# The last residual of a hybrid backbone layer, added to y by the transfers

### What does this kernel compute?

```
x = x + gate1 * rmsnorm(mix, post1)
h = rmsnorm(x, pre2) * (1.0 + scale2) + shift2
f = jnp.square(jax.nn.relu(h @ w1)) @ w2
x = x + gate2 * rmsnorm(f, post2)
```

### What does the change do?

SyncE stores each part of X1 to y in one transfer when all 16 chunks of it are made. At the end VectorE computes FT * g2p * RV in one instruction, in place of a product and a second instruction that added X1. GpSimd, after its last weight load, issues the 32 transfers of FT to y, which add to what is in y; they wait until the store of X1 has landed.

```diff
@@ sp_ffn
         for p in range(2):
-            for c in range(16):
-                e.wait_ge(sem('ft'), 16 * p + c + 1)
-                e.dma_start(yv[:, c, opart(p)], FT[:, c, opart(p)]).then_inc(sem('ys'), 16)
-        e.wait_ge(sem('ys'), 512)
+            e.wait_ge(sem('x1d'), 16 * p + 16)
+            e.dma_start(yv[:, :, opart(p)], X1[:, :, opart(p)]).then_inc(sem('ys%d' % p), 16)
+        e.wait_ge(sem('ya'), 512)
@@ pool_ffn, after the weight loads
+        yv = y.rearrange("(k p) n -> p k n", p=128)
+        for p in range(2):
+            e.wait_ge(sem('ys%d' % p), 16)
+            for c in range(16):
+                e.wait_ge(sem('ft'), 16 * p + c + 1)
+                e.dma_start(yv[:, c, opart(p)], FT[:, c, opart(p)], accum_op=ALU.add).then_inc(sem('ya'), 16)
@@ dve_ffn, last_part(c, p)
-            e.tensor_tensor(FT[:, c, opart(p)], FT[:, c, opart(p)], RV[p][:], ALU.mult).then_inc(sem('ftn'), 1)
-            e.scalar_tensor_tensor(FT[:, c, opart(p)], FT[:, c, opart(p)], g2p[:, c, p:p + 1], X1[:, c, opart(p)], ALU.mult, ALU.add
-                                   )._wait_ge(sem('ftn'), 16 * p + c + 1).then_inc(sem('ft'), 1)
+            e.scalar_tensor_tensor(FT[:, c, opart(p)], FT[:, c, opart(p)], g2p[:, c, p:p + 1], RV[p][:], ALU.mult, ALU.mult
+                                   ).then_inc(sem('ft'), 1)
```

### What did one profiled run look like?

How to read it: one execution, slowest core, us unless ns; L and a number is a source line. 1 busy time by engine, 2 the same in 40 slices (tenths; PEclk the granted TensorE clock), 3 DMA queues, 4 the chain that set the end, 5 groups by cost and what they waited for, 6 DMA issues and landing times.

```text
span 2417.8 us, 39995 instructions; the slowest of 8 cores (2407.9 to 2417.8 us)
## 1 busy us (share of the span) xinstructions
PE 1943.8 (80%) x12660; PEld 1220.4 (50%) x12660; DVE 1148.0 (47%) x3089; ACT 874.8 (36%) x2078; POOL 388.0 (16%) x632
## 2 busy tenths in 40 slices
PE   2246887887878787878888895596799999999993
PEld 0133555655565555556654442244366565665662
DVE  2415657575756666656657768634421111211106
ACT  1124646564655556564633433224311000111000
POOL 0111312222222223222210000011011101101000
PEclk8568868595959586877968995599999999999997
DMA  8983454536354544444454431299477555555552
GB/s 234 150 137 55 70 75 57 91 48 100 49 89 60 78 65 74 74 74 66 74 84 62 71 54 35 58 192 156 79 123 122 106 101 101 104 101 100 99 100 107
DMA packets 109527, 222.10 MB, mean 92 GB/s; under 512 B 9584, under 2 KB 62064, under 8 KB 109328
## 3 DMA queue, kind: packets, MB, share of 16 engines
q0 software_dynamic: 46224, 167.99, 43.1%
q1 hardware_dynamic: 63104, 51.55, 10.6%
HBM read 372.61 MB, written 14.86 MB: 160 GB/s over the span
## 4 chain that ended last, share of the span: by engine, by line
PE 63%; DVE 14%; issue 9%; DMA 8%; ACT 5%; DVEq 1%; POOL 0%; another core or an unknown queue 0%; ACTq 0%; SPq 0%; POOLq 0%
PE ps_f L1604 19%; PE ps_s L1604 12%; PE ps_f L802 11%; PE ps_i L946 5%; DMA wb<-w_ada 3%; PE ps_j L958 3%; PE ps_i L950 3%; DMA x<-xT 2%; DMA wb<-w_out 2%; PE ps_s L908 1%; PE ps_s L907 1%; DVE oo L1291 1%; ACT cqp L1017 1%; PE ps_s L909 1%; PE ps_s L895 1%
## 5 line engine op out<-in xcount | busy, mean ns | idle before, releaser
L802 PE MATMUL ps_f<-hT,wb 128*128 128x512 bf16 (+1 forms) x2240 | 464.9, 352 | 1.7 <-DMA wb<-w_in 1.6
L1017 ACT ACTIVATE cqp<-ps_i 128x512 fp32r<-128x512 f32 (+1 forms) x320 | 176.4, 551 | 315.5 <-PE ps_i L950 307.3
L1604 PE MATMUL ps_f<-yT,wb 128*128 128x256 bf16 (+1 forms) x1536 | 262.1, 330 | 21.3 <-ACT yT L1654 11.4
L802 PEld LDWEIGHTS ps_f<-hT,wb 128*128 128x128 bf16 x2240 | 207.1, 101 | 133.9 <-issue 24.5
L1604 PEld LDWEIGHTS ps_f<-yT,wb 128*128 128x128 bf16 x1536 | 150.8, 99 | 127.8 <-issue 34.5
L1604 PE MATMUL ps_f<-rtb,wb 128*128 128x512 bf16 (+1 forms) x1248 | 209.9, 327 | 0.0
L1722 DVE TENSOR_TENSOR rtb<-rl 128x512 bf16<-128x512 f32 (+1 forms) x128 | 66.5, 555 | 273.3 <-ACT rl L1680 273.3
L1604 PE MATMUL ps_s<-yT,wb 128*128 128x512 bf16 (+1 forms) x1024 | 177.9, 332 | 8.5 <-DMA wb<-w_out 8.5
L946 PE MATMUL ps_i<-cqp 128*128 128x128 f32 x512 | 140.0, 364 | 49.4 <-ACT cqp L1017 47.4
L1357 DVE TENSOR_TENSOR chr<-chr,ps_j 128x256 fp32r<-128x256 f32 x192 | 80.4, 419 | 194.0 <-PE ps_j L958 192.5
L1562 POOL DMA_DIRECT2D wb<-w x136 | 71.8, 528 | 624.8 <-PE ps_f L1604 372.8
(11 more groups left out here) (300 smaller groups left out, 3350.8 us busy)
## 6 DMA issues: line engine op xcount, KB each, us to landing
wb<-w POOLq DMA_DIRECT2D x136, 512.0 KB, 6.3
wb<-w_ada POOLq DMA_DIRECT2D x96, 512.0 KB, 10.1
wb<-w_in POOLq DMA_DIRECT2D x56, 512.0 KB, 7.6
bc<-scr_fm SPq DMA_DIRECT2D x128, 128.0 KB, 8.9
wb<-w_out POOLq DMA_DIRECT2D x32, 512.0 KB, 13.0
x<-xT SPq DMA_DIRECT2D x4, 2560.0 KB, 41.0
st_Cn<-stgb SPq DMA_DIRECT2D x32, 128.5 KB, 3.7
st_delta<-stg SPq DMA_DIRECT2D x64, 64.0 KB, 4.0
```

Of the source, the lines that this page charges most:

```text
L802: ins = e.matmul(PS[bank][:, 0:w], wb(i)[:, kc, :], hT[:, kc, c0:c1], start=kc == 0, stop=kc == 15)
L1017: e.activation(CQP[k % 2][:, 0:w].rearrange("p a d n -> p (a d n)").bitcast(F32R), PS['i'][:, 0:256 * w], AF.Copy)._wait_ge(sem('i_mm'), 6 ...
L1604: ins = e.matmul(PS[BK[j]][:, 0:HLEN[p]], wb(i)[:, kc, :], rhs, start=first and kc == 0, stop=last and kc == 15)
```

### How long did it take before?

| | us |
|---|---|
| time, median of 3 runs | 2416.0 (2415.33 to 2421.53) |
| the profiled execution | 2419.39 |
| its span, slowest core (all: 2407.9 to 2417.8) | 2417.8 |
| PE busy | 1943.8 (80%) |
| VectorE busy | 1148.0 (47%) |
| GpSimd busy | 388.0 (16%) |
| PE's part of the chain that ended last | 63% |
| VectorE's part of that chain | 14% |

### What was predicted before the run?

The prediction took VectorE to bound the tail before the change and the adding transfers after it. Its sum, +5 us for the store, -1 for the tail and a little for slower adding, gave 2421 us, range 2405 to 2440.

### Did it help?

The edit cost 0.61% of the run time.

The changed kernel took 2433.89 us (median of 4 runs, 2432.5 to 2435.05) against 2418.77 us for the kernel before on the same chip (now 4 runs): a ratio of 1.0061, 95% interval 1.0039 to 1.0083, so about 15 us slower. The profiled core ran 2432.9 us. In some executions the cores of one die show a lower granted clock (0.74 against 0.82) and take longer; the ratios in this document compare executions without that.

The account below looks back on a forecast made before the run.

Parts of the forecast that it names:

- the two places: The tail after the last matmul, and the early store of x1 during the w_out loads and w1 stage.
- the 5 us of the sum: Whole kernel: +5 us for the store, -1 for the tail, a little for slower adding, giving 2421 us.
- VectorE's 16 us: Tail: one instruction per pair, 19.7 us instead of about 36, would alone give 16 us, but transfers then set the end.
- The adding transfers would take some 34 us: Tail: transfers reading y and FT run from 2380.2 us to near 2416, gaining 1 to 2 us; slower adding expected.
- The early store would delay PE by about 5 us: w_out stretch: x1's 4.2 MB part shares engines with weights until 1669 us, delaying PE about 5 us, at most 11.
- The strongest rival: Tail: adding at the plain stores' rate, VectorE ends near 2403, kernel about 2406 us; no own chance, faster 0.22.

### Why the forecast of a small loss held, and what it mis-sized

The change replaces two VectorE instructions per chunk by one, stores x1 early, and lets GpSimd's transfers add the FFN's share to y. Forecast was 2421 us, 2405 to 2440, slower as the likeliest outcome; measured was 2433.9 us, 15 us over the kernel before. The direction and the two places came out as forecast. The loss was three times the 5 us of the sum, and it lies in the range because the range reached 24 us above the kernel before.

**VectorE's 16 us would not be gained, because the transfers would set the end: right.** This is the main cause of the loss: 32 adding transfers take 41.6 us from the first issue to the last landing in the median core, where VectorE's pairs and SyncE's stores had taken 36.6 us. With the transfers made plain (y then lacks x1) and all else kept, it was 21.0 us, 15.6 less than in the kernel before, and the kernel took 20 us less than the changed one. With VectorE's second instruction put back beside the adding, the kernel took the same time as the changed one, ratio 1.0061 in both. The single products took 17.0 us, where the forecast had 19.7; behind the transfers that changes nothing.

**The adding transfers would take some 34 us and end near 2416 us, for a gain of 1 to 2 us in the tail: the term that was mis-sized.** That price came from 181 GB/s, the written rate of the weight loads, which also read two bytes for each one written. It was said that no row showed an adding rate and that less was likely, but the sum allowed about 1 us for it. The adding moved 6.29 MB in 42.9 us of all engines, 147 GB/s, and 41.6 us passed from first issue to landing: some 7 us more. What in the adding is slow (the read of y, the memory or the engines) no run separates.

**The end of the core after the last landing: not in the forecast.** The forecast took the issuing engine to make no difference there. With GpSimd as the issuer, its final drain (the instruction that closes its program) returns 4.2 us after SyncE has seen the last landing, and the core ends 4.3 us after it, not 0.2. In the kernel before, moving one single store to GpSimd cost 6.5 us.

**The early store would delay PE by about 5 us: right.** Put into the kernel before by itself, the store cost 4.8 us (interval 2.2 to 7.5). Held back past the w_out loads in the changed kernel, it let the stretch from w_out to the end of the FFN fall from 817.2 to 810.4 us; the time fell by 5.8 us, which is not clear of the noise by itself. The store of 4.2 MB shares the engines with weight loads that PE waits for: with the store alone the wait after it grew from 12.9 to 17.3 us.

The sum in measured terms: -15.6 for VectorE's shorter chain, +20.6 for adding over plain transfers (41.6 - 21.0), +4.1 for the drain (4.3 - 0.2), +4.8 for the store: 13.9 us, against 14.8 by the ratio (0.0061 x 2418.77). The store's term is the least certain of the four.

The strongest rival was that adding would run at the plain stores' rate, so that VectorE's products set the end and the kernel takes 2406 us. It did not come true: plain transfers from GpSimd took 16.0 us of 16 engines (26.6% of 60 us), adding ones 42.9, 2.7 times as much. Nor could it have with these 32 transfers, for a reason that the forecast did not price: GpSimd takes 0.89 us to issue an adding transfer and 0.54 us for a plain one, so that its issues alone last 28.6 us, longer than the products.

The Trainium skill (DMA: Bandwidth & Descriptors, Rules for kernel authors) says that an accumulating transfer reads its destination and writes it later, and that it has to be issued from GpSimd. The times here agree with a read that is paid; no figure of the profile counts that read.

### What carries over to other kernels?

Moving an add from an engine into the transfers pays only if the DMA engines have the room: price it from a measured adding rate (here 147 GB/s over the last 6.3 MB, 2.7 times the engine time of plain writes), not from a plain or a converting one. Count the issues too, here 0.89 us of GpSimd each. If GpSimd issues a kernel's last transfer, look at what its final drain adds after the last landing; here 4 to 7 us that SyncE's stores don't pay. And that its data is ready does not make an early store free: look for what else the DMA engines carry in that stretch, and put it where the weights arrive ahead.

### What did the hardware show that was not expected?

The drain of GpSimd is one: it returns 4.2 us after SyncE has seen the last landing with adding transfers (all eight cores between 4.16 and 4.17), 6.8 to 7.1 us after it with 32 plain ones and 4.6 to 4.7 with a single plain one. Why these differ stays open. The profile's views put that wait down to PE's queue.

The other is that the adding rate is not constant. The DMA view of core 5, the first to reach its tail in the profiled execution, 2369 to 2414 us:

```profile
DMA  0289999999999999999999999999999999300000
GB/s 0 15 91 166 151 155 158 177 186 204 204 204 206 204 204 204 211 202 204 204 206 192 154 154 136 111 177 168 155 138 163 159 143 154 50 2 0 0 0 0
```

It adds at about 204 GB/s for 13 us and then falls to between 111 and 177, with the engines busy throughout. Core 2, which came 17 us later, is at 110 to 200 first and at a flat 190 to 193 in its last 10 us. Two cores that began 1 us apart (cores 0 and 1) took 45.4 and 43.5 us to the landing; cores 4 and 5, 13 us apart, took 41.5 and 39.5. The other profiles with adding transfers (the store held back, VectorE's second instruction put back) go the same way: in all three, neighbours that began up to 4 us apart took 41.9 to 44.4 us in the mean of the two, neighbours 5.6 to 13 us apart 40.5 to 42.0. That fits two neighbouring cores sharing a limit, but each core's times count from its own start and the cores' clocks were not matched, and no run had one core add alone: it is argued, not shown.

The Trainium skill (HBM Reference, Specifications (TRN2)) says that the two cores of a pair share their memory's bandwidth, each getting about 358 GB/s when both stream and about 425 alone. With one byte read and one written for each byte added, an estimate from that page is 179 GB/s for both and 212 alone. The trace's 204 and 190 to 193 GB/s lie between the two figures, its 111 to 177 below both; whether the neighbour was adding at the time no row shows.
